# Which engine splits six weight units, and where the gated products of paired heads stand

## The edit

Three edits. (a) The rests of tile units 6 to 9 are taken by VectorE alone, both halves, one after the other; GpSimd skips them. They are split while TensorE multiplies tile 1. (b) The rests of the first two output units (`U_OA`, `U_OA + 1`), split in the forgetting heads 9 and 10, are taken by GpSimd alone in one instruction; the split of `U_OA + 2` (rounding and rest) stands behind "turn_p" 3 of the last head, where it stood before the preceding head's last value product. (c) "gate_heads" of the even forgetting heads 8 to 14 stands after "turn_p" 4, where it stood before "turn_p" 3. Semaphore counts follow.

```diff
-        if i % 2 == 0:
-            order.append(("gate_heads", i // 2 - 1))
         if i == NH + 5:
             order.append(("load_gates",))
...
         order.append(("exp", i + 1, 1))
         turn(i, 4)
+        if i % 2 == 0:
+            order.append(("gate_heads", i // 2 - 1))
         turn(i, 5)
...
     def window_products(kt, then=()):
-        order.extend([("gates", kt), ("y", 0, kt, 0), ("y", 0, kt, 1), *then, ("split", U_OA + kt + WD)])
+        order.extend([("gates", kt), ("y", 0, kt, 0), ("y", 0, kt, 1), *then] + ([("split", U_OA + kt + WD)] if kt else []))
...
     window_products(0)
     value()
     turn(last, 3)
+    order.append(("split", U_OA + WD))
     order.append(("inverse", last))
...
-    vector_lo = [u for u in split_units if u >= U_TILE]
+    pool_both = tuple(range(U_OA, U_OA + WD))
+    vector_lo = [u for u in split_units if u >= U_TILE and u not in pool_both]
     vector_both = (U_OB + 1, U_OB + 2)
-    pool_lo = [u for u in split_units if (u not in first_no) and u not in vector_both]
+    vector_halves = tuple(range(U_TILE + 6, U_TILE + 10))
+    pool_lo = [u for u in split_units if (u not in first_no) and u not in vector_both + vector_halves]
...
-                        if what[0] in vector_both:
+                        if what[0] in vector_both + vector_halves:
                             continue
-                        lo_unit(gp, nc.gpsimd, unit_lo, what[0], 1)
+                        lo_unit(gp, nc.gpsimd, unit_lo, what[0], None if what[0] in pool_both else 1)
...
-                    if step == "split":
+                    if step == "split" and what[0] not in pool_both:
                         lo_unit(dv, nc.vector, unit_lo_v, what[0], None if what[0] in vector_both else 0)
+                        if what[0] in vector_halves:
+                            lo_unit(dv, nc.vector, unit_lo_v, what[0], 1)
```

More of the change, by code:

```diff
@@ L304, in build @@
     raw_no = {u: n for n, u in enumerate(raw_units)}
-    vector_lo = [u for u in split_units if u >= U_TILE]
+    pool_both = tuple(range(U_OA, U_OA + WD))
+    vector_lo = [u for u in split_units if u >= U_TILE and u not in pool_both]
     vector_both = (U_OB + 1, U_OB + 2)
-    pool_lo = [u for u in split_units if (u not in first_no) and u not in vector_both]
-    vector_lo_no, pool_lo_no = ({u: n for n, u in enumerate(part)} for part in (vector_lo, pool_lo))
+    vector_halves = tuple(range(U_TILE + 6, U_TILE + 10))
+    pool_lo = [u for u in split_units if (u not in first_no) and u not in vector_both + vector_halves]
+    vector_lo_no = {}
+    for n, u in enumerate(vector_lo):
+        vector_lo_no[u] = n + sum(1 for x in vector_halves if x < u)
+    pool_lo_no = {u: n for n, u in enumerate(pool_lo)}
     tile_bank = [TILE0, V_BANK, TILE0, V_BANK, TILE0, V_BANK, TILE0, TILE0]
@@ L663, in wait_lo @@
         def wait_lo(eng, u, halves=(0, 1)):
-            if u in vector_lo_no and (u < U_TILE or 0 in halves or u in vector_both):
+            if u in vector_halves:
+                eng.wait_ge(unit_lo_v, vector_lo_no[u] + 1 + max(halves))
+            elif u in vector_lo_no and (u < U_TILE or 0 in halves or u in vector_both):
                 eng.wait_ge(unit_lo_v, vector_lo_no[u] + 1)
-            if u in pool_lo_no and (u < U_TILE or 1 in halves):
+            if u in pool_lo_no and (u < U_TILE or 1 in halves or u in pool_both):
                 eng.wait_ge(unit_lo, pool_lo_no[u] + 1)
```

## What the kernel has to compute

```python
h = rms_norm(x, g_norm[l]) * (1.0 + scale[:, None, :]) + shift[:, None, :]
proj = h @ w_in[l]
qa, ka, va, za, qb, kb, vb, fb, zb, ga, gb = split_cols(proj, IN_SPLITS)
...
att_a = sliding_window_gqa_sinks(qa, ka, va, sinks[l])       # 8 heads, window 128
y_a = (att_a * jax.nn.silu(za)) @ w_o_swa[l]
...
att_b = forgetting_attention(qb, kb, vb, cum)                # 8 heads, all earlier tokens
y_b = (att_b * jax.nn.silu(zb)) @ w_o_fox[l]
merged = jax.nn.sigmoid(ga) * y_a + jax.nn.sigmoid(gb) * y_b
x = x + gate[:, None, :] * (merged @ w_out[l])
return rms_norm(x, g_final)
```

## Baseline

| | before |
|---|---|
| median of 3 runs | 465.4 us (464.87 to 466.46) |
| the profiled execution's own time | 467.09 us |
| its span, slowest core (6) | 465.3 us; all cores 462.8 to 465.3 |
| granted TensorE clock, by core | 0.992 to 0.996 |
| busy PE / DVE / ACT / POOL | 93% / 71% / 55% / 36% |
| chain that ended last | PE 69%, DMA 9%, DVE 8%, POOL 4%, issue 4%, ACT 3% |

### Its profile

The page is one execution under the profiler, slowest core; times in us unless marked ns, Lnnn a source line. Parts: engine busy times, 40 slices in busy tenths (PEclk is TensorE's granted clock), DMA queues, the critical chain, the costliest instruction groups (busy, mean ns, idle before and its releaser), DMA issues.

```text
span 465.3 us, 7840 instructions; the slowest of 8 cores (462.8 to 465.3 us)
## 1 busy us (share of the span) xinstructions
PE 434.4 (93%) x2810; PEld 383.1 (82%) x2810; DVE 331.3 (71%) x628; ACT 254.7 (55%) x467; POOL 166.5 (36%) x191
## 2 busy tenths in 40 slices
PE   3398999999999999999999999999999999999992
PEld 0397899999999999999877788888767777777881
DVE  1888737787878787845498555866589988736956
ACT  3567753442424242421774667776478788863622
POOL 3254532000000000020265845658445765366450
PEclk9999999999999999999999999999999999999997
DMA  7999574688966675434755454888985667938802
GB/s 200 310 319 338 195 261 106 164 216 216 266 168 211 148 219 173 106 83 88 236 164 157 148 162 139 221 243 263 295 239 193 230 201 249 319 120 252 263 1 90
DMA packets 48175, 92.77 MB, mean 199 GB/s; under 512 B 5301, under 2 KB 32373, under 8 KB 44918
## 3 DMA queue, kind: packets, MB, share of 16 engines
q1 hardware_dynamic: 48138, 92.27, 66.3%
HBM read 72.19 MB, written 20.07 MB: 198 GB/s over the span
## 4 chain that ended last, share of the span: by engine, by line
PE 69%; DMA 9%; DVE 8%; POOL 4%; issue 4%; ACT 3%; SPq 2%; DVEq 0%; POOLq 0%; ACTq 0%
PE ps L1042 14%; PE ps L1043 14%; PE ps L1044 14%; PE ps L1078 5%; PE ps L1076 5%; PE ps L1077 5%; DMA ada_b<-in_ada_t 4%; DMA ada_a<-in_ada_t 4%; PE ps L1351 3%; PE ps L1372 2%; PE ps L1333 2%; DVE h_own L2049 1%; PE ps L1334 1%; DVE neg_m L2040 1%; SPq L769 1%
## 5 line engine op out<-in xcount | busy, mean ns | idle before, releaser
L678 POOL TENSOR_TENSOR wd_lo<-raw,wd_hi 128x512 fp32r<-128x512 f32 (+1 forms) x39 | 56.4, 1446 | 199.0 <-ACT wd_hi L1443 180.8
L1042 PE MATMUL ps<-wd_hi,h_own 128*128 128x512 f32 (+1 forms) x144 | 56.4, 392 | 1.0 <-DVE wd_lo L678 0.9
L1044 PE MATMUL ps<-wd_hi,h_own 128*128 128x512 f32 (+1 forms) x144 | 54.9, 381 | 0.0
L1043 PE MATMUL ps<-wd_lo,h_own 128*128 128x512 f32 (+1 forms) x144 | 54.7, 380 | 0.0
L678 DVE TENSOR_TENSOR wd_lo<-raw,wd_hi 128x512 fp32r<-128x512 f32 (+1 forms) x38 | 33.8, 892 | 26.1 <-ACT wd_hi L1443 17.5
L1443 ACT ACTIVATE wd_hi<-raw 128x512 fp32r<-128x512 f32 x64 | 38.7, 628 | 20.5 <-PE ps L1044 18.4
L2049 DVE TENSOR_TENSOR h_own<-ps,h_own 128x512 fp32r<-128x512 f32 x48 | 31.8, 684 | 6.5 <-ACT h_own L1677 6.2
L1042 PE MATMUL ps<-wv_hi,h_odd 128*128 128x264 f32 (+1 forms) x128 | 36.1, 282 | 0.0
L1043 PE MATMUL ps<-wv_lo,h_odd 128*128 128x264 f32 (+1 forms) x128 | 36.1, 282 | 0.0
L1044 PE MATMUL ps<-wv_hi,h_odd 128*128 128x264 f32 (+1 forms) x128 | 36.1, 282 | 0.0
L1351 PEld LDWEIGHTS ps<-ident,p 128*128 128x128 f32 x224 | 27.1, 140 | 9.9 <-DVE az L2082 2.4
(11 more groups left out here) (317 smaller groups left out, 1346.0 us busy)
## 6 DMA issues: line engine op xcount, KB each, us to landing
raw<-in_w_units SPq DMA_DIRECT2D x52, 512.0 KB, 5.1
v_parts<-v_st SPq DMA_DIRECT2D x16, 512.0 KB, 3.9
kA<-k_parts SPq DMA_DIRECT2D x8, 1024.0 KB
v<-v_parts SPq DMA_DIRECT2D x8, 1024.0 KB, 7.0
xt<-in_x_t SPq DMA_DIRECT2D x7, 1024.0 KB, 8.1
ada_b<-in_ada_t SPq DMA_DIRECT2D x8, 512.0 KB, 17.4
k_parts<-k_hi SPq DMA_DIRECT2D x64, 64.0 KB, 2.6
k_parts<-k_lo SPq DMA_DIRECT2D x64, 64.0 KB, 2.3
```

The source lines that it names most:

```text
L678: engine.tensor_tensor(lo[:, cols], raw_of(u)[:, cols], f32(hi[:, cols]), ALU.subtract).then_inc(done, 1)
L1042: nc.tensor.matmul(o, hi, w_hi, start=begin, stop=False)
L1043: nc.tensor.matmul(o, hi, w_lo, start=False, stop=False)
L1044: return nc.tensor.matmul(o, lo, w_hi, start=False, stop=end)
```

## Expected

TensorE was taken to bound the kernel, 93% busy with 69% of the chain, so only its short waits could be won. The terms 0.8 + 1.1 + 0.6 - 1.6 gave 0.9 us less: 464.5 us, range 462.6 to 466.6 us.

## On the chip

Run time stayed within half a per cent, up by 0.23%.

| | before | after |
|---|---|---|
| median of the runs side by side | 465.4 us | 467.1 us |
| ratio of the comparable runs | 1 | 1.0023 (95%: 1.0014 to 1.0033) |
| the profiled execution's own time | 467.09 us | 467.16 us |
| its span, slowest core | 465.3 us | 465.1 us |

A few executions on either side, of 490 us and more, in which cores ran disturbed, are in no comparison; the medians above still contain them. By the ratio the change costs 1.1 us (0.7 to 1.5). The two profiled executions are nearly equal in span all the same, as the time up to the first product of tile 0 differs between executions and cores for reasons of its own (219.1 to 223.0 us in the two). So the comparison has to go by stages.

The account below looks back on a forecast made before the run.

Parts of the forecast that it names:

- Tile 1, VectorE alone taking the rests of four units: In tile 1, VectorE spared a stall beside GpSimd's split comes in time for TensorE's two waits: 0.8 us less.
- Splits of heads 9 and 10 by GpSimd alone: In heads 9 and 10, VectorE's split leaves the chain, part taken over by ScalarE's copies: 1.1 us less for both.
- The later split in the last head: ScalarE empties the value bank before rounding the third output unit; TensorE's 0.83 us wait mostly goes: 0.6 us less.
- The gate step: In four forgetting heads, waits for az go but shifted banks delay the next head's transposes 0: 1.6 us more.
- the 0.8 us of waits for az: TensorE's waits for az in three heads, 0.8 us, were to go with the later gate step.
- The product az standing between two rests on VectorE: On VectorE, az (0.42 us) comes between the rests, counted within the cost of the shifted bank rotation.
- The slower way that was named: Shifted banks cost 2.8 us, head 10's split delays key copies, splits bring 1.5 us: 467.7 us; slower by over 0.3%: 0.18.
- its first half: In four heads the shifted banks cost the full 0.7 us each, 2.8 us.
- Its second half: GpSimd's long split in head 10 delays its key copies by about 1 us more.

## Review

### Why the prediction was wrong

The forecast was 464.5 us, 0.9 us less than before; measured was a ratio of 1.0023, 1.1 us more. What made the kernel slower is the later place of the gate step, through the rotation of three PSUM banks. TensorE transposes each head's probabilities in six groups, 0 to 5, and the next head's transposes 0 got the bank of transposes 4 of the head in front, whose rest VectorE takes late, and TensorE waited 0.73 us for it in each of four heads. With the gate steps alone put back and the split edits kept, the kernel was 3.2 us faster than before (ratio 0.9932, interval 1.9 to 4.5 us), and the stretch of the forgetting heads fell from 78.7 to 75.3 us; with the gate steps alone moved it was 2.8 us slower than before (1.0061).

- Tile 1, VectorE alone taking the rests of four units: forecast 0.8 us less, measured 1.23. VectorE's small operations there no longer run into GpSimd's splits: one that took 1.39 us beside a split took 0.28 us. The Trainium skill, "SBUF — State Buffer", section "SBUF: two separate sides", says that a VectorE operation with two SBUF inputs and a GpSimd operation that reads SBUF exclude each other for a whole instruction; the rows agree, as the 0.28 us became 1.39 us beside a split of 1.45 us. The forecast went by two waits of TensorE for a unit's rest, 0.9 us together. The wait of 0.33 us stayed; the one of 0.60 us gave back 0.76 us from start to start, and a place that the list of waits doesn't show gave 0.37 us.
- Splits of heads 9 and 10 by GpSimd alone, forecast 1.1 us less: with the gate steps in their old place the forgetting stretch fell from 76.28 to 75.30 us, 1.0 us less. Beside the later gate steps, as in the change itself, the same edit is worth only 0.47 us (79.16 to 78.69 us): the two delays overlap there, which a sum of separate terms can't show.
- The later split in the last head, forecast 0.6 us less: the stretch from the first output product to the last fell by 0.56 us, from 52.91 to 52.35, and TensorE's wait for the value bank (the PSUM bank of the value products, emptied by ScalarE) from 0.83 to 0.2 us. Right.
- The gate step, forecast 1.6 us more: this is the step that failed. The mechanism was named, transposes 0 waiting for the rest of transposes 4; the size was not. "0.4 us more for each of four heads after the waits won" measured 0.85 us for each on average: 78.69 less 75.30 us is 3.4 us over four heads, 1.15 us for head 8 and 0.75 for each other. (Without the split edits it is 2.9 us, from 76.28 to 79.16.) Two things went wrong. First, the 0.8 us of waits for az (the product of gate and head output) were set off as won, but were mostly exchanged: in head 12 transposes 5, which used to wait for az, now took the bank of transposes 3 and waited 0.32 us for its rest, and started only 0.19 us earlier in the cycle. Head 8 had no wait for az to win at all. Second, the rest of the delay came whole through to the next maximum: transposes 0 started 0.70 us later in the cycle (7.81 us behind the last maximum instead of 7.11) and the maximum 0.75 us later (10.03 instead of 9.28). From transposes 0 to that maximum nothing took the delay up: TensorE went on without a further wait for another engine, and VectorE's idle time in front of the maximum, 0.21 us, ended with TensorE's score products before and after.
- The product az standing between two rests on VectorE (0.42 us) was counted as part of the cost. It costs nothing: taken earlier, in idle time, with the same banks, the time from gate step to gate step stayed at 18.90 us and the kernel at 1.0025.
- The slower way that was named had its first half right, the shifted banks at their full price (2.8 us; 2.9 measured without the split edits). Its second half, GpSimd's long split in head 10 delaying the work behind it, did not come: with the gate steps in their old place GpSimd was done early enough to idle 0.81 us before that head's work. The splits brought more than the 1.5 us it gave them.

With the measured sizes the sum is -1.2 - 1.0 - 0.6 + 3.4 = +0.6 us; the ratio's interval gives 0.7 to 1.5. The rest, half a microsecond by the ratio's middle, is not explained: the time before the first product of tile 0 varies by 4 us between cores and executions, so it can't be looked for there.

The wait is needed for what is computed: a bank can't be overwritten before it has been read. The Trainium skill, "PSUM — Partial Sum Buffer", section "Terms", adds that TensorE and ScalarE or VectorE on one bank and the same quarter of its partitions at once is an error of the chip; no run here shows that.

### What to carry to other kernels

When buffers are handed out in turn by an instruction's number in the list, moving one step changes who waits for whom for the next three users. Write the ring down before and after the move, with the time at which each holder is read, and take the whole difference of the start as the cost, unless slack in the cycle is shown. Here the step belonged in front of the late reader: with it one place earlier, between transposes 3 and 4, and everything else of the change kept, the kernel was 0.7% faster than before instead of 0.2% slower, most of it the gain of the split edits that the gate step had eaten. And price edits of one stage together: the split edit of heads 9 and 10 was worth 1.0 us or 0.47 us, by where the gate steps stood.

### What the runs showed of the hardware

Beside GpSimd's split of 128x1024 (2.39 us, one instruction, in the kernel with the gate steps put back, head 9, core 2) VectorE's operations that read PSUM kept their times: a maximum over a bank pair that started 0.53 us into such a split took 1.22 us, a rest that started 1.68 us into it 0.68 us. Operations of VectorE with both inputs in SBUF were the ones held up. In tile 1 of the kernel before three small ones took 1.39, 1.39 and 1.38 us beside splits, for 0.28 us; and in heads 9 and 10 VectorE's own half of a unit's rest took 1.46 and 1.33 us beside GpSimd's copies of the keys, for 0.69 us. So the same work given to GpSimd costs VectorE over a microsecond in tile 1 and nothing seen in the forgetting heads, where VectorE's neighbours read PSUM. One instruction over the whole unit isn't slower than two halves either: two splits of 128x512 take GpSimd 2 x 1.29 us, one of 128x1024 2.39 us.
